# Expert weights in a mixture-of-experts stage: the third stream's three loads are issued at another point of the round

## What was changed

For the first layer the loads of w1 and w3 leave the place behind `gate` of the last unit of a round, and the load of w2 leaves the place between `finished` and `store`. All three are issued in a new function that is called ahead of the three units of the next round, and once ahead of the last round. The second layer's order is as before.

```diff
                         if b == 0 and quarters:
                             w1, = third(it + 1, [0])
-                        if b == 2:
+                        if b == 2 and quarters:
                             w1, w3, w2 = third(it + 1, range(3))
                         gate(n + 1, (b + 1) % NSTREAM)
                         if b == 0 and quarters:
                             third_copied.wait(act, it)
                             load(0, w1, slot=3)
-                        if b == 2:
-                            if not quarters:
-                                load(0, w1)
+                        if b == 2 and quarters:
                             load(1, w3)
                         finished(n)
-                        if b == 2:
+                        if b == 2 and quarters:
                             load(2, w2)
                         store(n, b, it)
+
+                def next_third(it):
+                    if not quarters:
+                        for m, src in enumerate(third(it, range(3))):
+                            load(m, src)
 
                 turn_of_streams(0)
                 affine_used.wait(act, 1)
                 R.load_affine(act, 1)
                 with act.Fori(1, last) as it:
+                    next_third(it)
                     turn_of_streams(it)
+                next_third(last)
```

## What the kernel has to compute

```python
# hier_moe, cut: D_MODEL = 1024, D_EXPERT = 512, 32 experts, TOP_K = 2
expert = g_idx * EXP_PER_GROUP + e_idx          # two experts of each token
xs = h[slot_tok]                                 # rows gathered by expert, in blocks
def run(args):
    xb, e = args
    return (jax.nn.silu(xb @ w1[e]) * (xb @ w3[e])) @ w2[e]
ys = lax.map(run, (xs, block_e))
return jnp.zeros_like(h).at[slot_tok].add(ys * slot_gate[:, None])
```

## Where the time went without the edit

| what | value |
|---|---|
| time, median of 3 runs | 2904.06 us (2895.28 to 2904.76) |
| time of the profiled execution | 2897.28 us |
| its span | 2894.4 us |
| busy share of the span: TensorE, VectorE, ScalarE, GpSimd | 89%, 47%, 21%, 20% |
| TensorE's waits for third-stream matrices, 1480 to 2100 us | 36.8 us, 10 times, longest 5.9 us |
| DMA busy share and rate, 1800 to 1804 us | 1.01, 420 GB/s |
| DMA busy share and rate, 1684 to 1688 us | 0.19, 51 GB/s |

### Profiler output for the unedited kernel

How to read it: one execution, slowest core, us unless ns; L and a number is a source line. 1 busy time by engine, 2 the same in 40 slices (tenths; PEclk the granted TensorE clock), 3 DMA queues, 4 the chain that set the end, 5 groups by cost and what they waited for, 6 DMA issues and landing times. The chain is left out here.

```text
span 2894.4 us, 45610 instructions
## 1 busy us (share of the span) xinstructions
PE 2561.7 (89%) x17041; PEld 1722.9 (60%) x17042; DVE 1354.0 (47%) x2641; ACT 617.0 (21%) x1331; POOL 587.1 (20%) x596
## 2 busy tenths in 40 slices
PE   7999999999999999999978999889789885898764
PEld 6877856578886475556645555445358663454332
DVE  6752357427998962346453222222334743232223
ACT  3540158321000012107341000000031732000001
POOL 3432112004442001220203310010113022222111
PEclk9999899999999999999998999999889996899887
DMA  4223321118544753003028889999740327899996
GB/s 148 95 103 92 143 74 31 62 59 228 200 172 185 292 190 117 11 8 146 1 95 336 357 351 421 402 411 393 290 170 17 137 75 285 341 377 385 399 419 245
DMA packets 141485, 597.89 MB, mean 207 GB/s; under 512 B 22705, under 2 KB 43470, under 8 KB 94770
## 3 DMA queue, kind: packets, MB, share of 16 engines
q1 hardware_dynamic: 89856, 360.35, 32.8%
q10 hardware_dynamic: 42818, 214.92, 18.6%
q0 software_dynamic: 8688, 21.00, 2.0%
HBM read 577.26 MB, written 33.75 MB: 211 GB/s over the span
## 5 line engine op out<-in xcount | busy, mean ns | idle before, releaser
L1440 DVE SCALAR_TENSOR_TENSOR psum<-weight_ring,condition_rows 128x1024 f32<-128x1024 f32 x192 | 268.1, 1396 | 16.0 <-issue 0.9
L268 PE MATMUL psum<-weight_ring 128*128 128x256 f32 (+1 forms) x896 | 221.2, 397 | 3.3 <-POOL weight_ring L253 3.3
L3019 PE MATMUL psum<-weight_ring,residual 128*32 128x256 f32 x2176 | 143.1, 408 | 77.7 <-DMA weight_ring<-in_w_dram 48.5
L3008 PE MATMUL psum<-weight_ring,residual 128*64 128x256 f32 x1792 | 205.6, 383 | 0.5 <-issue 0.5
L268 PEld LDWEIGHTS psum<-weight_ring 128*128 128x128 f32 x896 | 169.9, 190 | 43.2 <-issue 4.6
L3008 PEld LDWEIGHTS psum<-weight_ring,residual 128*64 128x64 f32 x1792 | 127.3, 138 | 76.5 <-issue 16.9
L174 PE MATMUL psum<-ffn_hidden,weight_ring 128*128 128x512 f32 (+1 forms) x440 | 153.3, 511 | 4.1 <-DVE ffn_hidden L1485 4.1
L2952 POOL DMA_INDIRECT residual<-token_rows,gather_index x87 | 95.7, 1100 | 298.8 <-issue 281.4
L3019 PEld LDWEIGHTS psum<-weight_ring,residual 128*32 128x32 f32 x2176 | 72.9, 116 | 132.1 <-issue 97.6
L3008 PE MATMUL psum<-third_stream_weights,residual 128*64 128x256 f32 x896 | 118.0, 423 | 36.9 <-DMA third_stream_weights<-in_w_dram 36.8
L174 PEld LDWEIGHTS psum<-ffn_hidden,weight_ring 128*128 128x128 f32 x440 | 84.2, 192 | 73.1 <-issue 68.6
(11 more groups left out here) (536 smaller groups left out, 4654.2 us busy)
## 6 DMA issues: line engine op xcount, KB each, us to landing
third_stream_weights<-in_w_dram ACTq DMA_DIRECT2D x93, 2048.0 KB, 14.5
weight_ring<-in_w_dram SPq DMA_DIRECT2D x84, 2048.0 KB, 17.5
weight_ring<-in_w_ada_dram SPq DMA_DIRECT2D x24, 2048.0 KB, 8.4
weight_ring<-in_w_ffn_dram SPq DMA_DIRECT2D x11, 2048.0 KB, 12.4
weight_ring<-in_w_rnn_dram SPq DMA_DIRECT2D x8, 1536.0 KB, 6.6
weight_ring<-in_w_att_dram SPq DMA_DIRECT2D x6, 2048.0 KB, 8.0
weight_ring<-in_w_in_dram SPq DMA_DIRECT2D x6, 2048.0 KB, 8.8
weight_ring<-in_w_down_dram SPq DMA_DIRECT2D x8, 1408.0 KB, 6.1
```

The source lines that it names most:

```text
L268: last = c.nc.tensor.matmul(to, weights[:, k * P:(k + 1) * P], rhs[:, k], start=(starts and k == 0), stop=(stops and k == KH - 1), skip_gr ...
L1440: last = v.scalar_tensor_tensor(out=product, in0=w[:, t], scalar=1.0, in1=CR[:, n, :], op0=ALU.mult, op1=ALU.mult, accum_out=c.mod[:, i // ...
L3008: last = nc.tensor.matmul(ps[units.rows(o), 2 + b, 256 * m:256 * (m + 1)], XT[:, b, k % tiles, units.rows(k // tiles)], w[:, k, 256 * o:25 ...
L3019: last = nc.tensor.matmul(ps[units.rows(2 * m + o), 2 + b, 0:256], XT[:, b, k % tiles, units.rows(k // tiles)], w[:, k, 256 * o:256 * (o + ...
```

## Timing with the edit

Run time went up by 1.6%.

The changed kernel takes 2949.23 us (median of 4 runs, 2946.09 to 2951.72) where the kernel before takes 2902.91 us in the same comparison: a ratio of 1.0165, 95% interval 1.0149 to 1.018. It is 46.3 us slower.

A forecast was written before the change was run, and what follows sets the result against it. From about 1540 to 2080 us, TensorE was taken to bound light rounds and full DMA engines the heavy ones. Light rounds' 27 us and heavy rounds' 8 us make 35 us over 2904 us; predicted 2937 us, range 2912 to 2958.

The forecast's parts named there:

- The shift of the issue: First layer's third-stream loads: w1 and w3 issued 5.3 us later plus about 1 us for branch and register load, 6 us.
- The light rounds: Five rounds bringing few new ring matrices: w3 lands late, 4 us waiting plus 1.5 us slower matmuls each, 27 us.
- The slower matmuls: In a light round, a TensorE that has waited runs its next matmuls slower: 1.5 us.
- The heavy rounds: Seven rounds with two new experts, DMA engines full, w3 already late: 0 to 3 us each, 1.2 on average, 8 us.
- The way to the other side: Always-full DMA engines let ring matrices finish earlier, stores cost nothing; time stays at 2904 us; "the same" had 0.10.

## Review

### Why the prediction was right, and which term was too small

The prediction was slower, 2937 us in a range of 2912 to 2958; measured were 2949.23 us. Side and mechanism were right, the size was short by 12 us. Its sum, 2904 and 35 us, gives 2939 and not 2937. It did not say from what size on a time counts as slower: both its middle (1.1%) and the measured loss (1.65%, interval 1.49 to 1.8%) are small, and if two per cent were asked, both would be "the same", to which it gave 0.10.

**Main cause.** The third stream's weights have a buffer of their own and are sent for by ScalarE; those of the other two streams lie in the ring and are sent for by SyncE. In the four light rounds (those in which TensorE was never idle before; the ring moves 6.2 MB in each) w1 and w3 of the third stream now arrive too late. They are issued 6.4 us later, behind the down product and the store of the unit before, and by then the ring's loads begin too. These four rounds grew from 34.2 us to between 41.8 and 44.5 us each, 35.6 of the stage's 42.1 us. In all, TensorE's waits for the third stream rose from 36.8 to 66.5 us, and the matmuls behind them from 118.0 to 129.0 us. Two runs show the two parts of it. With all three loads behind the down product but ahead of the store, and so only 3.4 us later, the kernel lost 17.2 us instead of 46.3. With the ring's loads cut to an eighth in both orders, the same change cost the four rounds 7.8 us instead of 35.6; the rest needs the two streams to share the DMA engines.

**The shift of the issue.** Forecast at 6 us, of which 1 us for the loop's branch and the register load was an estimate. Measured: the first load left 0.14 us after the round's silu before and 6.50 us after it now, and 1.08 us lay between the end of the stores' issue and it. Right. w2 was forecast to move by 2 us; it moved by about 4 us, at no cost that shows: moving w2 alone, by about 3 us, left the time at 2900.32 against 2902.54 us.

**The light rounds, the term that was mis-sized.** The prediction took five rounds at 5.5 us: w3 landing "some 23 us after the old issue", 4 us of waiting and 1.5 us of slower matmuls, 27 us. Measured were 35.6 us in four rounds, 8.9 us each, and 3.3 us in the fifth, the first full round. In the four, 6.6 us each are waiting and 2.1 us slower matmuls. I had put w3 about 17 us after its new issue, in which 420 GB/s move 3.4 matrices, as if the ring's two would not count in full. In the round looked at (one of the four) the ring's load left 0.7 us behind the third stream's, each queue then moved 2.1 MB in 10 us, and w3's matmuls began 20.1 us after the issue: 26.5 us after the old place. Four matrices of 2.1 MB at the 420 GB/s of this stretch are 20 us, so the sum could have been made from the rows of before. And w1, which the prediction let pass without a wait, waited 1.90 us there: before it landed 7.7 us after its issue and was used at 14.5 us, and the shift together with a landing time of 10.2 us took more than that slack. The Trainium skill says, in "DMA: Bandwidth & Descriptors" under "Queues, rings and completion order", that each DMA engine takes turns between the queues that have work, packet by packet; the shares of 50.4% and 50.2% that the two queues had of the engines' time agree.

**The slower matmuls.** Forecast at 1.5 us for a light round, measured 2.1 us on average. In the round looked at, w3's matmuls took 5.85 us instead of 3.67, with the granted clock at 0.50 behind a wait of 5.35 us. Over the stage this is 11.0 us of the loss. The Trainium skill describes it in "TensorE: Matmul & The Clock Gate" under "HAM oscillation — how this bites in real kernels": a DMA wait between bursts of matmuls lets the clock fall, and the next burst starts slow. The trace agrees for this wait; behind another, of 3.65 us, the clock was 1.00.

**The heavy rounds.** These are the seven rounds in which TensorE waited for w3 before already; the ring moves up to 10.4 MB in them. Forecast at 0 to 3 us each, 8 us for seven; measured 2.6 us for seven, between -3.0 and +2.9 each. In six of them the two queues took 90 to 100% of the DMA engines' time, before and after; in the seventh, which became shorter, 76 and 80%. In one of them w3's matmuls began 25.0 us after the issue before the change and 19.3 us after it now. I read this as the ring's bytes being further along when the third stream begins; this comes from the traces alone, no run isolates it. So two errors partly cancel: the five rounds were forecast about 12 us too short and the heavy ones about 5 us too long. With the heavy rounds forecast right, the range, moved down by 5 us, would still hold the measured time, so the hit does not hang on that.

**The way to the other side.** That full DMA engines would hide the shift, and the time stay at 2904 us, held in the heavy rounds only. In the light round the queues had been idle when the third stream's loads left (223 GB/s in 1616 to 1620 us, none in the 4 us ahead), and the change let that idle time grow: in the four light rounds the two queues moved the same 13 MB a round, in 95 to 96% of the engines' time before and in 77 to 82% of it after.

The medians lie 46.3 us apart, the two profiled executions 48.8 us (2897.28 and 2946.09 us). Of the latter the stage accounts for 42.1, and 6.4 us lie ahead of it: its first loads are issued at 1537.6 us before and at 1544.0 us after. In the profiles of six kernels that are alike up to there this point lies between 1537.3 and 1544.0 us, and at 1543.8 us in one with the old order, so I count the 6.4 us as what the code ahead of the stage varies by; it is not explained further.

### What to carry to other kernels

A load's slack is the time from its issue to its use, less the landing time that it will have in its new company: ask which other queue begins in the same stretch, and add up the bytes of both up to the landing of the matrix in question. A lead of a few microseconds over another queue can be worth more than its own length, because what moves in it need not share the engines: here a lead that shrank by 6.4 us made w3 land about 12 us later in a light round. In an in-order engine that issues loads, the loads belong ahead of waits for results that have nothing to do with their buffers, as far as the buffers are free.

### What the runs showed of the hardware

In one light round a wait of 5.35 us was followed by 32 matmuls in 5.85 us instead of 3.67. A wait less than half as long also slowed the matmuls behind it. After the change w1's matmuls of one round waited 2.40 us and then took 5.36 us, at a granted clock of 0.69 from 1771 to 1775 us; in the same round w3's waited 3.65 us and took 3.67 us, at a granted clock of 1.00 from 1779 to 1787 us. From the timeline of TensorE after, 1764 to 1786 us:

```profile
1771.33 5.36 PE L3008 MATMUL psum<-third_stream_weights,residual 128*64 128x256 f32 x32 [2.40 <-DMA third_stream_weights<-in_w_dram]
...
1781.26 3.67 PE L3008 MATMUL psum<-third_stream_weights,residual 128*64 128x256 f32 x32 [3.65 <-DMA third_stream_weights<-in_w_dram]
```

So the length of one wait did not tell whether the clock would fall behind it. Ahead of the first wait TensorE had been busy for 16 us at a clock of 1.00 (1751 to 1767 us); the burst ahead of the second had begun slow. Why the two differ was not tried.
